# Transposing part of an MLP down-projection on TensorE: activations stand, weights stream as float32r halves

## The chip, the cores and the metric

One Trainium2 chip, all 8 cores (two dies of four). Every core runs the same program on its own tokens, and there is no communication between cores. The time is that of the slowest core in device microseconds, and the profile shown is that of the slowest core, core 0.

## The reference

A decoder trunk of two layers, width 1024, all in float32, run for a prompt of 1024 tokens (with 16 meta tokens ahead of it) and for 8 samples of 4 tokens. Each layer is a mixer (convolution and attention in layer 0, pooling in layer 1) and a squared-ReLU MLP, each with its own normalisation and residual:

```python
def sqrelu_mlp(x, w_up, w_down):
    return jnp.square(jax.nn.relu(x @ w_up)) @ w_down

x = x + sqrelu_mlp(rmsnorm(x, norm_mlp[layer]), w_up[layer], w_down[layer])
```

`w_up` is 1024 x 4096, `w_down` 4096 x 1024. The change concerns `w_down` of layer 0, output features 0 to 511.

## The kernel before

Each core has 128 prompt tokens of its own, 4 sample tokens, and in layer 0 also 15 tokens ahead of its own: 147 columns (N_L0) in layer 0, 132 (N1) in layer 1. All activations lie transposed, features on the 128 partitions and tokens along the free axis. Every weight is cut into 128x128 tiles, and `stream_tiles` (L98) fixes the one order in which TensorE uses them. Eight tiles make a block of 512 KB, two blocks one DMA of 1 MB; SyncE issues these DMAs into a ring of 12 slots (RAW_SLOTS, L72), waiting before each for the block that frees its slot (L332, L333). There are 156 blocks.

`product` (L367, its matmul in L371) is the one form of nearly all work: the weight tile stands in the array (the stationary operand), and the 147 or 132 token columns stream past it. A float32 product shows in the trace as two weight loads (PEld) and two matmul records (PE).

TensorE runs the blocks in order: input projection with attention between its blocks (`scores` L442, `turn_probs` L474, `values` L488, `values_small` L497: these use 64 rows or 64 columns of the array), output projection, up-projection 0, down-projection 0, pooling, up-projection 1, down-projection 1. `warm_up` (L583) runs bfloat16 matmuls before the first weights land.

The up-projection gives 32 hidden tiles. Pair by pair, VectorE applies the ReLU (`up_reads` L1017) and ScalarE squares into `hidden` (`square_hidden` L827). In the down-projection, `down_block` (L549), the loop over the 8 output feature blocks d is outside, that over the 32 hidden tiles k inside: 32 products accumulate one [128 features, 147 tokens] result, four weight blocks long. VectorE then scales it by the norm factor `rs2` and adds it to the residual (`down_add` L1027), and ScalarE derives from it the pooling input, the kept tail and the square for the next norm (`down0_after` L767, `keep_tail` L778; VectorE sums the squares in `add_square` L999). The norm factor comes from `mean` (L386) on TensorE and `norm` (L665) on ScalarE; `open_pair` (L523) makes TensorE wait until a PSUM bank pair has been read. Each engine runs its own instruction list in order; counters (semaphores) tie the lists together.

```python
def down_block(b, d, q, pair, n, h0):
    if q == 0 and d % 2 == 0:
        open_pair(pair)
    for i in range(BT):
        k = BT * q + i
        if d == 0 and k % 2 == 0:
            pe.wait_ge(h_ready, h0 + k // 2 + 1)
        product(b, i, PAIR_BANKS[pair] + d % 2, 0, hid[:, k, 0:n], k == 0, k == NFF - 1)
```

Of the kernel before, what the change touches and what calls it, by code (L numbers as in the profile page):

```python
# [14 lines left out]

F32, BF16 = mybir.dt.float32, mybir.dt.bfloat16
ALU = mybir.AluOpType
ACT = mybir.ActivationFunctionType
AX_X = mybir.AxisListType.X
# [2 lines left out]
P = 128  # L22
D = 1024
KC = D // P
# [38 lines left out]
B_OUT2 = B_OUT + 4  # L63
B_UP0 = B_OUT + 8
B_DN0 = B_UP0 + NFF
B_P0 = B_DN0 + 32
B_P1 = B_P0 + 1
B_UP1 = B_P1 + 1
B_DN1 = B_UP1 + NFF
BLOCKS = B_DN1 + 32  # L70
CHUNKS = BLOCKS // CB
RAW_SLOTS = 12  # L72
B_FIRST = 4
FIRST_FF = 6, 8
UP_SQUARES = 11
# [1 line left out]

PAIR_UP0, PAIR_DN0, PAIR_P, PAIR_UP1, PAIR_DN1 = 0, 16, 20, 24, 40
UP_BANKS = [0, 2, 4, 6] + [2 * (p % 3) for p in range(12)]
PAIR_BANKS = UP_BANKS + [0, 2, 0, 4] + [0, 2, 4, 6] + UP_BANKS + [0, 2, 4, 0]  # L80
CONV_BANKS = 0, 1, 2, 7
BANK_SMALL = 3

# [14 lines left out]
def stream_tiles():  # L98

    tiles = []  # L100
    for p in range(B_FIRST):
        tiles += [("in", 2 * p + i, n) for n in (16, 17, 12, 13) for i in range(2)]
    in_cols = [14, 15]
    for c in range(4):
        in_cols += [c, 4 + c, 8 + c]
    for n in in_cols:
        tiles += [("in", k, n) for k in range(KC)]
    tiles += [("out", k, d) for d in range(KC) for k in range(4, KC)]
    tiles += [("out", k, d) for d in range(KC) for k in range(4)]

    def up(layer):
        first = (B_UP0, B_UP1)[layer]
        return [(f"up{layer}", k, o) for b in range(first, first + NFF) for o, k in up_tile(b, first)]

    def down(layer):
        return [(f"down{layer}", k, d) for d in range(KC) for k in range(NFF)]

    tiles += up(0) + down(0)
    tiles += [("pool", 2 * g + k, 2 * g + e) for g in range(4) for e in range(2) for k in range(2)]
    tiles += up(1) + down(1)  # L120
    assert len(tiles) == BLOCKS * BT
    return tiles

# [9 lines left out]
def trunk_program(nc, ins, outs):  # L133
    with ExitStack() as ctx:
        def sem(name):
            return ctx.enter_context(nc.semaphore(name))
# [3 lines left out]
        def place(name, shape, dtype=F32, at=None):  # L140
            size = 2 if dtype == BF16 else 4
            for s in shape[1:]:
                size *= s
            if at is None:
                at = where[0]
                where[0] = (at + size + 31) // 32 * 32
                assert where[0] <= nc.sbuf_usable_end, (name, where[0])
            return nc.alloc_sbuf_tensor_at(name, shape, dtype, offset=at)
# [8 lines left out]
        win = place("win", [P, 2, 2, N_TIME])  # L157
        hid_at = where[0]
        hid = place("hidden", [P, NFF, N0])
        where[0] = hid_at + 4 * NFF * 2 * N_L0  # L160
        const = place("const", [P, C_COLS])
        masks = place("masks", [P, 2 * W + KSM])
        prm = place("params", [P, G_ALL + 2])
# [1 line left out]
        sinks = place("sinks", [P, N_HEADS + 2])  # L165
        nsinks = place("nsinks", [P, N_HEADS + 2])
        t_sb = place("t_sb", [P, 2, N_L0])
        s_sb = place("s_sb", [P, 2, 2, N_L0])
        sums = place("sums", [P, 2, NX])
        rs = place("rs", [P, NX])  # L170
        rs2 = place("rs2", [P, NX])
# [16 lines left out]
        def scratch(name, shape, dtype=F32):  # L188
            at = left[0]
            n = 4  # L190
            for s in shape[1:]:
                n *= s
            left[0] = (at + n + 31) // 32 * 32
            assert left[0] <= hid_at + 4 * NFF * 2 * N_L0, name
            return place(name, shape, dtype, at)

        sq_at = left[0]
# [58 lines left out]

        relu_made, h_ready, down_read = sem("relu_made"), sem("h_ready"), [sem(f"down_read{n}") for n in range(2)]
        tail_made, tail_ready = sem("tail_made"), sem("tail_ready")
        z_ready, z_read, mapped = sem("z_ready"), sem("z_read"), sem("mapped")
        y_ready = sem("y_ready")  # L260

# [21 lines left out]
            return acc[:, BANK_SMALL, R_SM * unit:R_SM * (unit + 1)].rearrange("p (t n) -> p t n", t=HEADS)[:, :, 0:n]  # L283


        DOWN0 = {B_DN0 + 4 * d + 3: d for d in range(KC)}
        DOWN1 = {B_DN1 + 4 * d + 3: d for d in range(KC)}

        def up_pairs(b, first):
# [76 lines left out]
        def _(pe):  # L366
# [182 lines left out]
            def down_block(b, d, q, pair, n, h0):  # L549

                if q == 0 and d % 2 == 0:
                    open_pair(pair)
                for i in range(BT):
                    k = BT * q + i
                    if d == 0 and k % 2 == 0:
                        pe.wait_ge(h_ready, h0 + k // 2 + 1)
                    product(b, i, PAIR_BANKS[pair] + d % 2, 0, hid[:, k, 0:n], k == 0, k == NFF - 1)

            def pool_block(b, g0):

# [29 lines left out]
            for b in range(BLOCKS):  # L590

                wait_raw(b)
                if b < B_FIRST:
                    first_products(b)
                elif b < B_OUT:
                    in_block(b)
                elif b < B_UP0:
                    out_block(b)
                elif b < B_DN0:
                    up_block(b, B_UP0, PAIR_UP0, 1, C_PRE, N_L0)  # L600
                elif b < B_P0:
                    d, q = divmod(b - B_DN0, 4)
                    down_block(b, d, q, PAIR_DN0 + d // 2, N_L0, 0)
                elif b == B_P0:
                    pe.wait_ge(pool_old_ready, 1)
                    pe.wait_ge(sums_ready[2], 1)
                    nc.tensor.matmul(acc[:, 7, 0:N_L0], mean_w[:, :], sums[:, 0, 0:N_L0], start=True, stop=False)
                    pool_block(b, 0)
                elif b == B_P1:
                    pool_block(b, 2)  # L610
                elif b < B_DN1:
                    up_block(b, B_UP1, PAIR_UP1, 3, C_OWN, N1)
                else:
                    d, q = divmod(b - B_DN1, 4)
                    down_block(b, d, q, PAIR_DN1 + d // 2, N1, NFF // 2)

                if b == 3:
                    pe.wait_ge(mean_w_ready, 1)
                    mean(0, 7, NX)
                if b == 5:  # L620
                    pe.wait_ge(const_in, 16)
                    k_stats()
                    turn_v()
                if b == 6:
                    q_stats(0)
                if b == 7:
                    q_stats(1)
                if b == 8:
                    scores()
                if b == 9:  # L630
                    scores_small()
                if b == 12:
                    turn_probs(0)
                if b == 13:
                    turn_probs(1)
                    turn_probs_small()
                if b == 14:
                    values()
                if b == 15:
                    values_small()  # L640
                if b == B_UP0 + 30:
                    mean(1, 6, N_L0)
                if b == B_UP1 + 30:
                    mean(3, 6, N1)

        @block.scalar
        def _(act):
# [17 lines left out]
            def norm(n, bank, width, power, dst):  # L665
                act.wait_ge(mean_made[n], 1)
                rsqrt(dst[:, 0:width], acc[:, bank, 0:width], width, power, rs_ready[n])
# [159 lines left out]
            def square_hidden(b, first, h0, n):  # L827

                for p in up_pairs(b, first):
                    act.wait_ge(relu_made, h0 + p + 1)  # L830
                    nc.scalar.activation(hid[:, 2 * p:2 * p + 2, 0:n], s_sb[:, (h0 + p) % 2, :, 0:n], ACT.Square)\  # L831
                        .then_inc(h_ready, 1)

            for b in range(B_UP0, BLOCKS):
                if B_UP0 <= b < B_DN0:
                    square_hidden(b, B_UP0, 0, N_L0)
                if B_UP1 <= b < B_DN1:
                    square_hidden(b, B_UP1, NFF // 2, N1)
                for n, first, c0, width in ((1, B_UP0, C_PRE, N_L0), (3, B_UP1, C_OWN, N1)):
# [2 lines left out]
                        act.wait_ge(block_done, b)  # L842
                        square_pair(n, i // 4, c0, width)
                if b == B_DN0:
                    norm(1, 6, N_L0, -1.0, rs2)
                if b in DOWN0:
                    d = DOWN0[b]
                    down0_after(d)
# [20 lines left out]
        def _(dve):  # L869
# [147 lines left out]
            def up_reads(b, first, pair0, h0, n):  # L1017

                for p in up_pairs(b, first):
                    dve.wait_ge(block_done, b + 1)  # L1020
                    if h0 + p >= 2:
# [2 lines left out]
                    nc.vector.tensor_scalar(s_sb[:, (h0 + p) % 2, :, 0:n], pair_out(PAIR_BANKS[pair0 + p], n), 0.0, None, ALU.max)\  # L1024
                        .then_inc(relu_made, 1)

            def down_add(layer, b, bank, d, n, c0, done):  # L1027

                t, x = t_sb[:, d % 2, 0:n], xT[:, d, c0:c0 + n]
                dve.wait_ge(block_done, b + 1)  # L1030
                nc.vector.tensor_tensor(t, acc[:, bank, 0:n], rs2[:, 0:n], ALU.mult).then_inc(down_read[layer], 1)  # L1031
                dve.wait_ge(down_read[layer], d + 1)
                nc.vector.tensor_tensor(x, x, t, ALU.add).then_inc(done, 1)  # L1033
                dve.wait_ge(done, d + 1)
# [101 lines left out]
            for b in range(B_UP0, BLOCKS):  # L1136
                if B_UP0 <= b < B_DN0:
                    up_reads(b, B_UP0, PAIR_UP0, 0, N_L0)
                for n, first, width in ((1, B_UP0, N_L0), (3, B_UP1, N1)):
                    i = b - first - UP_SQUARES  # L1140
                    if 0 < i < 17 and i % 4 == 1:
                        add_square_pair(n, i // 4, width)
# [131 lines left out]
```

## Time and profile before

| what | value |
|---|---|
| median of 3 runs | 331.0 us (330.71 to 331.02) |
| the profiled execution, its own time | 330.85 us |
| span of its slowest core, core 0 | 329.1 us |
| spans of its 8 cores | 326.8 to 329.1 us |
| TensorE matmul busy | 322.6 us, 98% of the span |
| VectorE, ScalarE busy | 71.2 us, 54.2 us |
| share of TensorE in the chain that ended last | 92% |

The span runs from the first to the last instruction of a core; the execution's own time has some 1.8 us around it. A matmul record in the trace is longer than the time by which it delays the next one, since matmuls are pipelined; so the pace of TensorE is read from stretches (how many records began in how many us), not from the duration of one.

### The profile page before, as it was taken

The numbers are of one execution on the slowest core, as the hardware profiler recorded it, in microseconds if no ns is written. First come the engines' busy times: TensorE is split into PE (matmuls) and PEld (weight loads), VectorE is DVE, ScalarE is ACT, GpSimd is POOL, SyncE is SP. The second block draws the span as 40 slices with busy tenths as digits, with TensorE's granted clock in tenths as the row PEclk, the third lists the DMA queues.
The fourth block names the chain that finished last, engine by engine and source line by source line (L and its number), as shares of the span: only waits on it lengthen the run. The fifth ranks groups of instructions, "written<-read, shape, count | busy, mean of one in ns | idle before, by whom it ended". The sixth has DMA issues, their size and how long they took to land.

```text
span 329.1 us, 5924 instructions; the slowest of 8 cores (326.8 to 329.1 us)
## 1 busy us (share of the span) xinstructions
PE 322.6 (98%) x2632; PEld 315.4 (96%) x2632; DVE 71.2 (22%) x212; ACT 54.2 (16%) x157; POOL 5.5 (2%) x15
## 2 busy tenths in 40 slices
PE   7989999999999999999999999999999999999995
PEld 5879897999999999999999999999999999999995
DVE  1421795311111111100111111752122110001100
ACT  2324263011111111111111111512112110000000
POOL 0000300100000000000000000000000000000000
PEclk9999999999999999999999999999999999999999
DMA  6999999998999999999877777689989989800000
GB/s 169 301 326 330 328 290 342 334 125 173 314 341 337 347 340 342 341 342 346 286 259 278 263 269 268 222 283 292 287 298 302 284 270 305 307 27 16 2 16 18
DMA packets 14777, 84.87 MB, mean 258 GB/s; under 512 B 2224, under 2 KB 3648, under 8 KB 5024
## 3 DMA queue, kind: packets, MB, share of 16 engines
q1 hardware_dynamic: 14480, 84.10, 79.9%
q8 instruction: 21, 0.34, 0.4%
q0 software_dynamic: 272, 0.39, 0.4%
q14 instruction: 4, 0.03, 0.0%
HBM read 83.72 MB, written 0.93 MB: 257 GB/s over the span
## 4 chain that ended last, share of the span: by engine, by line
PE 92%; DMA 4%; SPq 2%; issue 0%; DVE 0%; DVEq 0%
PE acc L371 89%; DMA w_raw<-in_stream 4%; SPq L307 1%; SPq L315 1%; PE acc L452 1%; PE acc L492 1%; PE acc L478 1%; PE acc L505 0%; PE acc L438 0%; SPq L320 0%; SPq L312 0%; PE acc L470 0%; PE acc L389 0%; PE acc L421 0%; PE acc L429 0%
## 5 line engine op out<-in xcount | busy, mean ns | idle before, releaser
L371 PEld LDWEIGHTS acc<-acts,w_raw 128*128 128x128 f32 x1312 | 161.0, 190 | 4.9 <-issue 1.6
L371 PE MATMUL acc<-acts,w_raw 128*128 128x147 f32 (+4 forms) x1312 | 164.8, 287 | 0.9 <-DMA w_raw<-in_stream 0.8
L371 PE MATMUL acc<-hidden,w_raw 128*128 128x147 f32 (+1 forms) x1024 | 121.9, 282 | 0.0
L371 PEld LDWEIGHTS acc<-hidden,w_raw 128*128 128x128 f32 x1024 | 121.7, 190 | 0.0
L1024 DVE TENSOR_SCALAR s_sb<-acc 128x294 f32<-128x294 f32 (+1 forms) x32 | 14.1, 448 | 88.7 <-PE acc L371 84.7
L831 ACT ACTIVATE hidden<-s_sb 128x294 f32<-128x294 f32 (+1 forms) x32 | 13.7, 436 | 97.0 <-DVE s_sb L1024 97.0
L1031 DVE TENSOR_TENSOR t_sb<-acc,rs 128x147 f32<-128x147 f32 (+1 forms) x16 | 4.8, 303 | 104.0 <-PE acc L371 104.0
L371 PE MATMUL acc<-mix,w_raw 128*128 128x147 f32 x128 | 16.2, 288 | 0.0
L371 PEld LDWEIGHTS acc<-mix,w_raw 128*128 128x128 f32 x128 | 16.1, 190 | 0.0
L658 ACT ACTIVATE acts<-residual,params 128x147 f32<-128x147 f32 (+2 forms) x20 | 7.8, 428 | 34.5 <-DVE residual L997 18.2
L772 ACT ACTIVATE pool_h<-residual,params 128x4 f32<-128x4 f32 x8 | 2.4, 296 | 49.0 <-DVE residual L1033 49.0
L587 PE MATMUL acc<-busy 128*128 128x256 bf16 x40 | 6.3, 336 | 2.1 <-DVE busy L1077 2.1
L587 PEld LDWEIGHTS acc<-busy 128*128 128x128 bf16 x40 | 4.7, 121 | 3.4 <-DVE busy L1077 2.1
L1033 DVE TENSOR_TENSOR residual<-residual,t_sb 128x147 f32<-128x147 f32 (+1 forms) x16 | 4.9, 304 | 0.6
L673 ACT ACTIVATE probs<-acc,soft 128x256 f32<-128x256 f32 x8 | 3.7, 472 | 6.7 <-DVE soft L888 6.7
L371 PE MATMUL acc<-pool_h,w_raw 128*128 128x162 f32 x32 | 4.7, 300 | 0.0
L371 PEld LDWEIGHTS acc<-pool_h,w_raw 128*128 128x128 f32 x32 | 4.5, 190 | 0.0
L997 DVE TENSOR_TENSOR residual<-residual,acc 128x294 f32<-128x294 f32 x4 | 1.8, 460 | 11.8 <-PE acc L371 11.8
L361 POOL DMA_DIRECT2D out_pool_new<-tail x1 | 0.6, 556 | 204.6 <-DVE tail L1165 204.6
L764 ACT ACTIVATE ln<-residual 128x294 f32<-128x294 f32 (+1 forms) x8 | 3.4, 419 | 0.0
L662 ACT ACTIVATE ln<-acc,params 128x296 f32<-128x296 f32 (+3 forms) x5 | 2.2, 445 | 5.9 <-PE acc L421 3.6
L773 ACT ACTIVATE pool_h<-residual,params 128x143 f32<-128x143 f32 x8 | 3.2, 399 | 0.0
(125 smaller groups left out, 100.8 us busy)
## 6 DMA issues: line engine op xcount, KB each, us to landing
w_raw<-in_stream SPq DMA_DIRECT2D x76, 1024.0 KB, 12.3
w_raw<-in_stream SPq DMA_DIRECT2D x3, 512.0 KB, 9.9
residual<-in_x_cols SPq DMA_DIRECT2D x4, 276.0 KB, 7.3
out_y_cols<-residual SPq DMA_DIRECT2D x4, 132.0 KB, 2.3
w_raw<-in_stream SPq DMA_DIRECT2D x2, 256.0 KB, 4.7
masks<-in_masks SPq DMA_DIRECT2D x1, 266.0 KB, 17.5
const<-in_const SPq DMA_DIRECT2D x1, 128.0 KB, 9.2
out_pool_new<-tail POOLq DMA_DIRECT2D x1, 76.0 KB, 5.7
```

What stands on the lines that cost most here:

```text
L307: sp.dma_start(raw_block(b), stream[b // CB, :, b % CB * BW:(b % CB + 1) * BW]).then_inc(first_in[b], 16)
L315: sp.dma_start(xT[:, 2 * i:2 * i + 2, :], ins["x_cols"][:, 2 * i:2 * i + 2, :]).then_inc(x_in[i], 16)
L371: ins_ = nc.tensor.matmul(acc[:, bank, c0:c0 + n], w, x, start=first, stop=last)
L452: ins_ = nc.tensor.matmul(scores_view(g)[:, t, :], qT[rows, t, HALO:HALO + OWN], kT[rows, 0:2 * W], start=True, stop=True)
L587: nc.tensor.matmul(acc[:, 7, 0:2 * W], busy[:, 0:P], busy[:, :], start=True, stop=True)
L658: return nc.scalar.activation(acts[:, k, c0:c0 + width], xT[:, k, c0:c0 + width], ACT.Copy, scale=gain(col + k))
L673: nc.scalar.activation(out[:, t], src[:, t], ACT.Exp, bias=s[:, NM, t:t + 1], accum_out=s[:, SM, t:t + 1])
L764: nc.scalar.activation(ln[:, 0:2 * width].rearrange("p (a n) -> p a n", a=2), xT[:, 2 * p:2 * p + 2, c0:c0 + width], ACT.Square).then_inc( ...
L831: nc.scalar.activation(hid[:, 2 * p:2 * p + 2, 0:n], s_sb[:, (h0 + p) % 2, :, 0:n], ACT.Square)\
L1024: nc.vector.tensor_scalar(s_sb[:, (h0 + p) % 2, :, 0:n], pair_out(PAIR_BANKS[pair0 + p], n), 0.0, None, ALU.max)\
L1031: nc.vector.tensor_tensor(t, acc[:, bank, 0:n], rs2[:, 0:n], ALU.mult).then_inc(down_read[layer], 1)
L1033: nc.vector.tensor_tensor(x, x, t, ALU.add).then_inc(done, 1)
```

## The change

For layer 0 and output features 0 to 511 (four of the eight feature blocks) the operands change places. The loop over k is outside. For each k the hidden tile's first 128 tokens stand, and 512 columns of weights stream into one bank (`own`, bank 7), as float32r. Hidden tile and weights are each split into a high part (ScalarE writes a float32r copy) and a low part (VectorE subtracts the high part), and three products are taken: high x high, low x high, high x low. The other 19 tokens stand as 32 columns of plain float32 (13 of them are computed twice and not used), and each of the four 128-column weight tiles streams past them into its own 32 partitions of bank 6. At the end both results are copied out of PSUM, turned back by five transposes and added to the residual for all four feature blocks at once. Features 512 to 1023 and layer 1 stay as they were. The weight ring goes from 12 to 10 slots. The diff, cut to its core (tiles and semaphores that are only declared are left out):

```diff
@@ -63,13 +63,15 @@
 B_DN0 = B_UP0 + NFF
+B_ROWS = B_DN0 + 16
 B_P0 = B_DN0 + 32
 CHUNKS = BLOCKS // CB
-RAW_SLOTS = 12
+RAW_SLOTS = 10
+SPLITS = 4
 B_FIRST = 4
...
@@ -77,7 +79,7 @@
 UP_BANKS = [0, 2, 4, 6] + [2 * (p % 3) for p in range(12)]
-PAIR_BANKS = UP_BANKS + [0, 2, 0, 4] + [0, 2, 4, 6] + UP_BANKS + [0, 2, 4, 0]
+PAIR_BANKS = UP_BANKS + [7, 7, 0, 4] + [0, 2, 4, 6] + UP_BANKS + [0, 2, 4, 0]
 CONV_BANKS = 0, 1, 2, 7
...
@@ -112,12 +114,11 @@
-    def down(layer):
-        return [(f"down{layer}", k, d) for d in range(KC) for k in range(NFF)]
-    tiles += up(0) + down(0)
+    tiles += up(0)
+    tiles += [("down0", k, d) for k in range(NFF) for d in range(4)]
+    tiles += [("down0", k, d) for d in range(4, KC) for k in range(NFF)]
     tiles += [("pool", 2 * g + k, 2 * g + e) for g in range(4) for e in range(2) for k in range(2)]
-    tiles += up(1) + down(1)
+    tiles += up(1) + [("down1", k, d) for d in range(KC) for k in range(NFF)]
     assert len(tiles) == BLOCKS * BT
...
@@ -157,7 +158,12 @@
         hid = place("hidden", [P, NFF, N0])
-        where[0] = hid_at + 4 * NFF * 2 * N_L0
+        h_hi = place("h_hi", [P, NFF, P], F32R)
+        h_lo = place("h_lo", [P, NFF, P], F32R)
+        w_hi = place("w_hi", [P, SPLITS, 4 * P], F32R)
+        w_lo = place("w_lo", [P, SPLITS, 4 * P], F32R)
+        own_rows = place("own_rows", [P, 4 * P])
+        last_rows = place("last_rows", [P, P])
         const = place("const", [P, C_COLS])
...
@@ -283,7 +294,7 @@
-        DOWN0 = {B_DN0 + 4 * d + 3: d for d in range(KC)}
+        DOWN0 = {B_DN0 + 4 * d + 3: d for d in range(4, KC)}
         DOWN1 = {B_DN1 + 4 * d + 3: d for d in range(KC)}
...
@@ -550,11 +561,39 @@
                     open_pair(pair)
+                    if b == B_ROWS:
+                        pe.wait_ge(rs_ready[1], 1)
                 for i in range(BT):
                     product(b, i, PAIR_BANKS[pair] + d % 2, 0, hid[:, k, 0:n], k == 0, k == NFF - 1)
+            def rows_block(b):
+                for half in range(2):
+                    k = 2 * (b - B_DN0) + half
+                    own, raw = acc[:, 7, :], raw_block(b)[:, 4 * P * half:4 * P * (half + 1)]
+                    if half == 0:
+                        pe.wait_ge(h_split, k // 2 + 1)
+                        pe.wait_ge(h_ready, k // 2 + 1)
+                    pe.wait_ge(w_split, k + 1)
+                    nc.tensor.matmul(own, h_hi[:, k, :], w_hi[:, k % SPLITS, :], start=k == 0, stop=False)
+                    nc.tensor.matmul(own, h_lo[:, k, :], w_hi[:, k % SPLITS, :], start=False, stop=False)
+                    nc.tensor.matmul(own, h_hi[:, k, :], w_lo[:, k % SPLITS, :], start=False, stop=k == NFF - 1)\
+                        .then_inc(half_used, 1)
+                    for d in range(4):
+                        ins_ = nc.tensor.matmul(acc[32 * d:32 * (d + 1), 6, 0:P], hid[:, k, N_L0 - 32:N_L0],
+                                                raw[:, P * d:P * (d + 1)], start=k == 0, stop=k == NFF - 1)
+                ins_.then_inc(block_done, 1)
+            def turn_rows():
+                pe.wait_ge(own_read, 1)
+                pe.wait_ge(last_read, 1)
+                for d in range(4):
+                    nc.tensor.transpose(acc[:, 2, P * d:P * (d + 1)], own_rows[:, P * d:P * (d + 1)], ident)
+                nc.tensor.transpose(acc[:, 3, 0:P], last_rows[:, :], ident).then_inc(rows_turned, 1)
...
@@ -639,7 +680,10 @@
                 if b == B_UP0 + 30:
-                    mean(1, 6, N_L0)
+                    pe.wait_ge(relu_made, 14)
+                    mean(1, 0, N_L0)
+                if b == B_ROWS:
+                    turn_rows()
                 if b == B_UP1 + 30:
...
@@ -828,12 +872,38 @@
                     act.wait_ge(relu_made, h0 + p + 1)
+                    if h0 == 0:
+                        nc.scalar.activation(h_hi[:, 2 * p:2 * p + 2, :], s_sb[:, p % 2, :, 0:P], ACT.Square).then_inc(h_high, 1)
                     nc.scalar.activation(hid[:, 2 * p:2 * p + 2, 0:n], s_sb[:, (h0 + p) % 2, :, 0:n], ACT.Square)\
                         .then_inc(h_ready, 1)
+            def high_w(k):
+                b = B_DN0 + k // 2
+                c = b // CB
+                act.wait_ge(raw_in[c % RAW_SLOTS], 16 * (c // RAW_SLOTS + (c % RAW_SLOTS >= B_FIRST // CB)))
+                if k >= SPLITS:
+                    act.wait_ge(half_used, k - SPLITS + 1)
+                nc.scalar.activation(w_hi[:, k % SPLITS, :], raw_block(b)[:, 4 * P * (k % 2):4 * P * (k % 2 + 1)], ACT.Copy)\
+                    .then_inc(w_high, 1)
+            def read_own_rows():
+                act.wait_ge(block_done, B_ROWS)
+                nc.scalar.activation(own_rows[:, :], acc[:, 7, :], ACT.Copy).then_inc(own_read, 1)
                     square_hidden(b, B_UP0, 0, N_L0)
+                if B_DN0 - 2 <= b < B_ROWS - 2:
+                    for half in range(2):
+                        high_w(2 * (b + 2 - B_DN0) + half)
+                if b == B_ROWS - 1:
+                    read_own_rows()
+                if b == B_ROWS:
+                    for d in range(4):
+                        down0_after(d)
+                        keep_tail(d)
                 if B_UP1 <= b < B_DN1:
...
@@ -842,7 +912,7 @@
                 if b == B_DN0:
-                    norm(1, 6, N_L0, -1.0, rs2)
+                    norm(1, 0, N_L0, -1.0, rs2)
                 if b in DOWN0:
...
@@ -1023,6 +1093,38 @@
                         .then_inc(relu_made, 1)
+            def low_hidden(p):
+                dve.wait_ge(h_high, p + 1)
+                dve.wait_ge(h_ready, p + 1)
+                nc.vector.tensor_tensor(h_lo[:, 2 * p:2 * p + 2, :], hid[:, 2 * p:2 * p + 2, 0:P],
+                                        h_hi[:, 2 * p:2 * p + 2, :].bitcast(F32), ALU.subtract).then_inc(h_split, 1)
+            def low_w(k):
+                b = B_DN0 + k // 2
+                dve.wait_ge(w_high, k + 1)
+                nc.vector.tensor_tensor(w_lo[:, k % SPLITS, :], raw_block(b)[:, 4 * P * (k % 2):4 * P * (k % 2 + 1)],
+                                        w_hi[:, k % SPLITS, :].bitcast(F32), ALU.subtract).then_inc(w_split, 1)
+            def read_last_rows():
+                dve.wait_ge(block_done, B_ROWS)
+                nc.vector.tensor_copy(last_rows[:, :], acc[:, 6, 0:P]).then_inc(last_read, 1)
+            def add_rows():
+                dve.wait_ge(rows_turned, 1)
+                first = rs2[:, 0:P].unsqueeze(1).to_broadcast([P, 4, P])
+                last = rs2[:, P:N_L0].unsqueeze(1).to_broadcast([P, 4, N_L0 - P])
+                nc.vector.tensor_tensor(t_rows[:, :, 0:P], acc[:, 2, :].rearrange("p (d n) -> p d n", d=4), first, ALU.mult)
+                nc.vector.tensor_tensor(t_rows[:, :, P:N_L0], acc[:, 3, 0:P].rearrange("p (d n) -> p d n", d=4)
+                                        [:, :, 32 - (N_L0 - P):32], last, ALU.mult).then_inc(down_read[0], 4)
+                dve.wait_ge(down_read[0], 4)
+                x = xT[:, 0:4, C_PRE:C_FAR]
+                nc.vector.tensor_tensor(x, x, t_rows[:, :, :], ALU.add).then_inc(x_new[2], 4)
+                dve.wait_ge(x_new[2], 4)
...
@@ -1136,6 +1238,20 @@
                     up_reads(b, B_UP0, PAIR_UP0, 0, N_L0)
+                    for p in up_pairs(b, B_UP0):
+                        if p:
+                            low_hidden(p - 1)
+                if b == B_DN0:
+                    low_hidden(NFF // 2 - 1)
+                if B_DN0 - 2 <= b < B_ROWS - 2:
+                    for half in range(2):
+                        low_w(2 * (b + 2 - B_DN0) + half)
+                if b == B_ROWS - 1:
+                    read_last_rows()
+                if b == B_ROWS:
+                    add_rows()
+                    for d in range(4):
+                        add_square(2, d, N_L0)
                 for n, first, width in ((1, B_UP0, N_L0), (3, B_UP1, N1)):
```

## Rows read from the trace of the kernel before

**Rows 1.** The page of the slowest core: span, busy time, clock in 40 slices.

```profile
span 329.1 us, 5924 instructions; the slowest of 8 cores (326.8 to 329.1 us)
...
PE 322.6 (98%) x2632; PEld 315.4 (96%) x2632; DVE 71.2 (22%) x212; ACT 54.2 (16%) x157; POOL 5.5 (2%) x15
...
PEclk9999999999999999999999999999999999999999
```

**Rows 2.** Chain that ended last, in order of time: start us, us, what.

```profile
29.29 2.03 PE acc L371 x16
...
33.82 1.93 PE acc L452 x16
35.75 2.22 PE acc L371 x16
...
45.04 0.87 PE acc L478 x8
...
51.25 1.87 PE acc L492 x8
53.12 2.23 PE acc L371 x16
55.34 1.05 PE acc L505 x16
...
138.87 66.00 PE acc L371 x528
...
266.13 59.41 PE acc L371 x528
```

**Rows 3.** Busy time in one stretch, instructions on the tile hidden alone.

```profile
core 0: us, PE busy (x) PEld busy (x) ACT busy (x), PEclk, DMA share, GB/s
140.70:172.70 32.00, 31.99 (x256) 32.00 (x257) 0.45 (x1) 1.00 0.89 307
```

**Rows 4.** Groups by line and shape: count, busy us, mean ns, idle before.

```profile
L371 PEld LDWEIGHTS acc<-hidden,w_raw 128*128 128x128 f32 x1024 | 121.7, 190 | 0.0
...
L371 PE MATMUL acc<-hidden,w_raw 128*128 128x147 f32 x512 | 64.2, 288 | 0.0
...
L371 PE MATMUL acc<-hidden,w_raw 128*128 128x132 f32 x512 | 57.8, 276 | 0.0
...
L831 ACT ACTIVATE hidden<-s_sb 128x264 f32<-128x264 f32 x16 | 6.6, 423 | 41.5 <-DVE s_sb L1024 41.5
...
L800 ACT ACTIVATE sq_x<-residual 128x552 f32<-128x552 f32 x4 | 2.6, 648 | 0.0
...
L924 DVE TENSOR_TENSOR probs<-probs,soft 128x1024 f32<-128x1024 f32 x2 | 2.4, 1224 | 0.1
...
L1049 DVE TENSOR_TENSOR z<-z,rs_time 128x324 f32<-128x324 f32 x2 | 1.0, 495 | 0.1
```

**Rows 5.** Timeline of TensorE, 6.2 to 7.9 us: the bfloat16 warm-up.

```profile
5.93 2.24 PE L587 MATMUL acc<-busy 128*128 128x256 bf16 x19
```

**Rows 6.** Lines 587, 478, 492: duration ns min/median/max.

```profile
L587 PEld LDWEIGHTS acc<-busy x40: 97/98/152, 2.1 to 8.0; 128*128 128x128 bf16 x40
...
L478 PEld LDWEIGHTS acc<-const,probs x16: 139/141/142, 44.8 to 48.4; 128*128 128x128 f32 x16
...
L492 PEld LDWEIGHTS acc<-probsT,v_rows x8: 133/137/138, 51.2 to 52.1; 128*64 128x64 f32 x8
L492 PE MATMUL acc<-probsT,v_rows x8: 592/593/643, 51.2 to 52.5; 128*64 128x512 f32 x8
```

**Rows 7.** Timeline: the first loads of line 492, and the first record behind it.

```profile
51.18 0.20 PEld L492 LDWEIGHTS acc<-probsT,v_rows 128*64 128x64 f32 x4
...
53.05 0.39 PE L371 MATMUL acc<-acts,w_raw 128*128 128x149 f32 x1
```

**Rows 8.** Timeline where the up-projection ends, 140.8 to 142 us.

```profile
140.71 1.54 PE L371 MATMUL acc<-hidden,w_raw 128*128 128x147 f32 x11
...
140.91 0.47 DVE L1024 TENSOR_SCALAR s_sb<-acc 128x294 f32<-128x294 f32 x1 [3.79 <-PE acc L371]
141.41 0.45 ACT L831 ACTIVATE hidden<-s_sb 128x294 f32<-128x294 f32 x1 [3.80 <-DVE s_sb L1024]
141.76 0.37 ACT L662 ACTIVATE ln<-acc,params 128x147 f32<-128x147 f32 x1
```

**Rows 9.** Waits (first SyncE's own queue), then DMA issues: KB, us to landing.

```profile
SPq L333 <- PE acc L371: 230.3, 63, 7.1
...
PEld acc L371 <- DMA w_raw<-in_stream: 1.5, 2, 1.3
...
w_raw<-in_stream SPq DMA_DIRECT2D x76, 1024.0 KB, 12.3
```

**Rows 10.** Timeline behind feature block 0 of the first down-projection.

```profile
172.91 0.31 DVE L1031 TENSOR_TENSOR t_sb<-acc,rs 128x147 f32<-128x147 f32 x1 [6.09 <-PE acc L371]
...
173.60 0.30 ACT L772 ACTIVATE pool_h<-residual,params 128x4 f32<-128x4 f32 x1 [6.98 <-DVE residual L1033]
173.81 0.40 ACT L773 ACTIVATE pool_h<-residual,params 128x143 f32<-128x143 f32 x1
174.11 0.31 ACT L758 ACTIVATE ln<-residual 128x147 f32<-128x147 f32 x1
174.32 0.29 ACT L780 ACTIVATE tail<-residual,params 128x19 f32<-128x19 f32 x1
```

More of the change, by code:

```diff
@@ L14 @@
 from concourse import mybir
-F32, BF16 = mybir.dt.float32, mybir.dt.bfloat16
+F32, F32R, BF16 = mybir.dt.float32, mybir.dt.float32r, mybir.dt.bfloat16
 ALU = mybir.AluOpType
@@ L167, in trunk_program @@
         t_sb = place("t_sb", [P, 2, N_L0])
+        s_at = where[0]
         s_sb = place("s_sb", [P, 2, 2, N_L0])
+        t_rows = place("t_rows", [P, 4, N_L0], F32, s_at)
         sums = place("sums", [P, 2, NX])
@@ L193, in scratch @@
             left[0] = (at + n + 31) // 32 * 32
-            assert left[0] <= hid_at + 4 * NFF * 2 * N_L0, name
+            assert left[0] <= hid_at + 4 * NFF * (N0 + 2 * P), name
             return place(name, shape, dtype, at)
@@ L258, in trunk_program @@
         tail_made, tail_ready = sem("tail_made"), sem("tail_ready")
+        h_high, h_split = sem("h_high"), sem("h_split")
+        w_high, w_split, half_used = sem("w_high"), sem("w_split"), sem("half_used")
+        own_read, last_read, rows_turned = sem("own_read"), sem("last_read"), sem("rows_turned")
         z_ready, z_read, mapped = sem("z_ready"), sem("z_read"), sem("mapped")
@@ L600, in _ @@
                     up_block(b, B_UP0, PAIR_UP0, 1, C_PRE, N_L0)
+                elif b < B_ROWS:
+                    rows_block(b)
                 elif b < B_P0:
```

## The prediction

> **What bounds the kernel now.** I read the page first: TensorE is busy in 98% of the span, and its clock is granted in full in all 40 slices [rows 1]. Then the chain that ended last, in order of time: from 21 us on it is TensorE alone, piece after piece without a gap [rows 2]. So the time is the sum of TensorE's paces, and whatever the change adds or takes there appears in full, while ScalarE and VectorE matter only where TensorE comes to wait for them.
>
> The stage in question is easily cut out: the first four feature blocks of down-projection 0 are 128 products, 256 records, and take 32.00 us [rows 3]. That is 125.0 ns a record, 1000 ns for each k (four products of two records). The second stretch gives the law of the pace: 528 records of 132 columns take 59.41 us [rows 2], 112.5 ns each. 15 columns fewer save 12.5 ns, so a float32 record costs 0.833 ns a column and 2.5 ns besides: 109 ns for 128 columns (the eight transposes of line 478 agree, 0.87 us [rows 2]) and 429 ns for 512. Weight loads of 190 ns hide behind the record before [rows 4].
>
> **The change, part by part.** *Removed:* 32.00 us of TensorE.
>
> *Added, three float32r products of 512 columns for each k.* No float32r runs here. The lower bound is bfloat16: 19 records of 256 columns lie in 2.24 us [rows 5]; without the 0.27 us that the last is shown, 18 steps of 109.3 ns, or 0.417 ns a column: 216 ns for 512. The upper bound is a float32 record, 429 ns, or two of them, 858 ns. A float32 product is two records at twice bfloat16's price, so four passes; the kernel itself now writes out three of the four high and low combinations, each with operands cut short, which is one pass. I take 216 ns, 648 ns for three.
>
> *Added, the 19 tokens.* Each of four float32 matmuls is two records of 109 ns. Do four that write different partitions run side by side? The halves of line 492 do: 8 records of 429 ns would be 3.43 us in a row and take 1.87 us [rows 2]. Four at once are not shown. I take all four (218 ns, and 20 ns for starting four streams: an estimate, since four loads of line 492, of 133 to 138 ns [rows 6], lie within 0.20 us [rows 7], of which 0.05 is the first pair's load, so that two begin within some 10 ns); the other bounds are two by two (+218 ns) and one by one (+654 ns).
>
> *Added, the change between whole array and quarters, twice for each k.* This is the term that decides. Line 492's four steps of 429 ns make 1.716 us, and the chain has 1.87: 0.154 us more. Its first record is 643 ns where the others are 593 [rows 6], so 0.050 us is the load of 64 columns that nothing hides; the other 0.10 passes before it. On the way back, 16 records of 149 columns take 2.23 us where 16 behind untiled work take 2.03 [rows 2]: 0.20 us, of which 0.10 is the unhidden load of 128 columns (the first record is 0.39 us [rows 7], others 0.29) and again 0.10 is idle. The stretch behind line 452, which uses 64 rows, has 2.22 us: the same. In line 505, four groups with 16, 128, 4 and 128 rows take 1.05 us [rows 2] for eight steps of 56 ns: 0.15 us more for each group, with no wait on another engine between them. And untiled transposes show nothing of the kind. So a change costs 95 ns, plus the next load. For 32 columns the load is half of 0.050, 27 ns. For the float32r tile on return the bounds are 105 ns (float32) and about 13 (bfloat16's load is 98 ns against 190 [rows 4, 6], 92 shorter); the load of a float32 tile in one record, before the transposes, is 141 ns [rows 6], 49 shorter: 56 ns. I take that, since float32r too has four bytes and one record. The Trainium skill ("TensorE: Matmul & The Clock Gate", Weight-path perf modes) has a fast weight load for 128 weights of any type but FP32; were float32r such a type, the sum would be 1.4 us lower, at 335.6 us, and no run here shows it.
>
> For each k: 648 + 95 + 27 + 238 + 95 + 56 = 1159 ns instead of 1000. Over 32: 37.1 us instead of 32.0, **+5.1 us** (+3.7 to +6.7 by the bounds of the load).
>
> *Added, five transposes* behind the first ordinary block: 5 x 109 ns, **+0.55 us**, with no change of tiling, as line 478 shows.
>
> *Added waits on TensorE.* Each k waits for its low weights, and everything TensorE has left is queued behind. The high copy of 512 columns is about 615 ns on ScalarE (552 take 648, 264 take 423), the difference about 690 ns on VectorE (1024 take 1224, 324 take 495) [rows 4]. Both are below 1159 and run in parallel on different k, four slots deep, so after the start they are covered; were TensorE as fast as 700 ns a k, VectorE would bound. The start isn't covered: k = 0 and 1 are prepared two blocks early, but k = 2 stands on ScalarE behind the last ReLU pair. In the trace VectorE's last ReLU starts 0.20 us after down-projection's first record and ScalarE's square 0.70 us after it [rows 8]. The new high square goes there (about 0.32 us to the next one's start), then the old square (0.35, as there), then the high copy (0.615) and the difference (0.69): about 2.75 us, where TensorE asks for k = 2 after 2 x 1.159 = 2.3. **+0.45 us**, bounds 0 and 1. From k = 3 on TensorE is the later one. ScalarE's wait for a used slot has the norm queued behind it; its result is wanted only after all 32 k. VectorE's wait for the high part has the last hidden difference behind it, wanted at k = 30.
>
> *At no cost:* the weight ring of 10 slots. SyncE waits for TensorE 230.3 us in 63 waits, and TensorE waits for weights only twice, 1.5 us, at the start [rows 9]. A chunk is now requested 18 blocks ahead, 18 x 2.0 us, and lands in a median of 12.3 us. The cover goes only if landing takes 30 us. The copies out of PSUM (0.6 us) hide behind the first ordinary block, 2.0 us. The sixteen small ScalarE operations that now come in one heap (in a block before: some 1.0 us from the first's start to the next round [rows 10], so 4 us) end before block d = 4 has work, or little after it; nothing of TensorE's waits for them until pooling, 24 us later.
>
> **Sum:** 5.1 + 0.55 + 0.45 = +6.1 us. The profiled execution has 330.85 us (the median, 331.0, is 0.15 above): 336.95, given as **337.0 us**.
>
> **Rivals.** *The changes of tiling are hidden (faster).* If loads are pulled ahead and the array needn't empty, each k is 648 + 238 = 886 ns, 28.35 us in all: -3.65 + 1.0 = -2.65, so 328.2 us. It decides from the point where both changes of a k together cost under 83 ns (1000 - 886 - 31 for the transposes and the start). Against it: all changes in the trace, into, out of and inside lines 452, 492 and 505, cost 0.15 to 0.20 us each. For it: none of them stands beside float32r, and the records around three of them carry waits. 0.12. The Trainium skill ("TensorE: Matmul & The Clock Gate", Step-by-step) says that the array's queue pulls a weight load ahead of a running matmul. By it the loads of 27 and 56 ns would vanish, 2.7 us, at 334.3 us; the rows behind line 492 disagree, as the load stands open there.
>
> *The quarters run two by two.* Only two streams at once are shown. +218 ns a k, +7.0 us: 343.9 us. 0.10.
>
> *A stream is half as fast*: float32r at float32's pace (3 x 213 ns, +20.4 us, 357.4 us), or the quarters one by one (+20.9 us, 357.9 us). Against it: the pass count and line 492. 0.07.
>
> *The change doesn't do what it says:* float32r runs as two float32 records, 3 x 858 ns: +61.6 us, 398.6 us. 0.01.
>
> **How the numbers follow.** The forecast holds 0.70, from 335.5 to 339 by the load and the start. The range, 333 to 345, adds the two by two case and loads pulled ahead: 0.80, and leaves out the hidden changes and the slow streams. About 0.2%, 0.7 us, is what a measurement of this kernel can tell from no change. Faster is the first rival, 0.10; 0.02 of that rival, a pair near 83 ns, is the same; the rest is slower, 0.88.
>
> **What would show it.** Right: 32 repeats of about 1.16 us, three float32r records 216 ns apart, an idle tenth of a microsecond, four pairs of quarter records within some 240 ns, another idle tenth; one wait of under a microsecond at k = 2; 109 ns for each transpose; rows of layer 1 as before. Wrong: steps of 429 ns between float32r records, quarter records in a row, repeats under 0.97 us, or TensorE waiting for VectorE at every k.

## The result, and the profile after

The changed kernel takes 340.62 us (median of 5 runs, 340.3 to 340.76) where the kernel before takes 331.0: ratio 1.0282, interval 1.0259 to 1.0306. The forecast was 337.0 us, in a range of 333 to 345: the sign and the range held, but of a loss of 9.6 us only 6.0 were forecast. In the runs of the experiments some cores of a chip often had a lower granted clock; times given there are those of undisturbed executions, with all eight cores at full clock, and rows, stretches and spans are of cores at full clock.

The page of the profile: TensorE is still busy nearly throughout, at a full clock.

```profile
span 337.7 us, 6286 instructions; the slowest of 8 cores (336.1 to 338.1 us)
...
PE 330.8 (98%) x2733; PEld 304.6 (90%) x2733; DVE 97.7 (29%) x256; ACT 78.8 (23%) x206; POOL 5.5 (2%) x15
...
PEclk9999999999999999999999999999999999999999
```

The busy share says nothing here: 98% before and after, though the stage contains empty stretches, because records are shown longer than they hold the array. PEld, the weight loads, fell from 96% to 90%. What happened is in the chain of core 5, in order of time (start us, us, what). Line 382 is the ordinary product, 581 to 583 are the three float32r products of one k, 586 the quarters, 595 and 596 the transposes:

```profile
138.25 2.01 PE acc L382 x16
...
140.29 0.47 DVE s_sb L1094
...
140.78 0.22 ACT h_hi L876
...
141.11 0.43 ACT hidden L877
141.54 0.53 ACT w_hi L887
...
142.10 0.70 DVE w_lo L1108
...
142.93 0.47 PE acc L581
...
144.22 0.43 PE acc L581
144.65 0.23 PE acc L582
144.88 0.23 PE acc L583
145.12 0.36 PE acc L586 x8
...
179.18 0.43 PE acc L581
...
180.43 2.20 PE acc L382 x16
182.62 0.44 PE acc L595 x4
183.06 0.11 PE acc L596
183.17 30.00 PE acc L382 x240
...
274.43 59.41 PE acc L382 x528
```

The reader is to see four things. First the start: the chain runs through the last ReLU, two squares, the high copy and the difference to the third k at 142.93. Second the period: k = 3 begins at 144.22, k = 31 at 179.18, so 28 periods of 1.249 us, where four ordinary products took 1.000 [rows 3]. Third the ends of a period: the first float32r product has 0.43 us where the second and third have 0.23, and the first ordinary block behind the quarters 2.20 where a block has 2.00. Last, everything behind is as it was: the last stretch of 528 records has 59.41 us, as in [rows 2].

From 138.25 to the end of that last stretch, 333.84, are 195.59 us; before, from 138.87 to 325.54, 186.67. That is 8.92 us of the 9.0 by which the slowest core's span grew (329.1 to 338.1). The profiled execution's own time grew by 9.45 (330.85 to 340.3); the other 0.45 us lie around the span. That part isn't shown to be the change's: in the five executions of the changed kernel the time is 1.7 to 2.6 us longer than the slowest core's span.

The groups by line and shape (count, busy us, mean ns, idle before) give the pieces:

```profile
L1108 DVE TENSOR_TENSOR w_lo<-w_raw,w_hi 128x512 fp32r<-128x512 f32 x32 | 21.8, 691 | 15.7 <-ACT w_hi L887 15.7
L887 ACT ACTIVATE w_hi<-w_raw 128x512 fp32r<-128x512 f32 x32 | 19.7, 629 | 15.2 <-PE acc L583 15.2
...
L582 PEld LDWEIGHTS acc<-w_hi,h_lo 128*128 128x128 f32 x32 | 6.0, 189 | 0.0
...
L581 PEld LDWEIGHTS acc<-w_hi,h_hi 128*128 128x128 f32 x32 | 6.0, 186 | 6.6 <-issue 4.0 <-DVE w_lo L1108 2.6
L586 PEld LDWEIGHTS acc<-w_raw,hidden 128*32 128x32 f32 x256 | 5.0, 107 | 11.7 <-issue 11.7
```

VectorE's difference takes 691 ns and ScalarE's copy 629, each then idle until the other or TensorE allows the next. The weight load of a float32r tile is 186 to 189 ns long, as long as that of a float32 tile, 190 [rows 4]. The trace calls these records float32; that they aren't shows in the copies, which write fp32r, and in their pace.

### The profile page after: what moved, and what is told of

Its sections match the earlier page's. It is cut to its first block, busy times and chain, and to the rows that moved or that the text cites. A ratio compares the mean times of both kernels' runs of the same rounds, so it can differ in the third digit from the quotient of the medians.

```text
span 337.7 us, 6286 instructions; the slowest of 8 cores (336.1 to 338.1 us)
## 1 busy us (share of the span) xinstructions
PE 330.8 (98%) x2733; PEld 304.6 (90%) x2733; DVE 97.7 (29%) x256; ACT 78.8 (23%) x206; POOL 5.5 (2%) x15
## 4 chain that ended last, share of the span: by engine, by line
PE 97%; DVE 1%; ACT 0%; issue 0%; DVEq 0%
PE acc L382 81%; PE acc L581 4%; PE acc L586 3%; PE acc L583 2%; PE acc L582 2%; PE acc L626 2%; PE acc L463 1%; PE acc L503 1%; PE acc L489 1%; PE acc L516 0%; PE acc L449 0%; PE acc L400 0%; PE acc L481 0%; DVE w_lo L1108 0%; DVE busy L1179 0%
## 5 line engine op out<-in xcount | busy, mean ns | idle before, releaser
L382 PE MATMUL acc<-hidden,w_raw 128*128 128x132 f32 (+1 forms) x768 | 90.2, 280 | 0.0
L382 PEld LDWEIGHTS acc<-hidden,w_raw 128*128 128x128 f32 x768 | 89.8, 190 | 0.2 <-issue 0.2
L1108 DVE TENSOR_TENSOR w_lo<-w_raw,w_hi 128x512 fp32r<-128x512 f32 x32 | 21.8, 691 | 15.7 <-ACT w_hi L887 15.7
L887 ACT ACTIVATE w_hi<-w_raw 128x512 fp32r<-128x512 f32 x32 | 19.7, 629 | 15.2 <-PE acc L583 15.2
L876 ACT ACTIVATE h_hi<-s_sb 128x256 fp32r<-128x256 f32 x16 | 6.7, 416 | 49.9 <-DVE s_sb L1094 49.9
L581 PE MATMUL acc<-w_hi,h_hi 128*128 128x512 f32 x32 | 15.9, 497 | 0.4 <-DVE w_lo L1108 0.4
L586 PE MATMUL acc<-w_raw,hidden 128*32 128x128 f32 x256 | 13.6, 285 | 0.0
L583 PE MATMUL acc<-w_lo,h_hi 128*128 128x512 f32 x32 | 12.7, 395 | 0.0
L582 PE MATMUL acc<-w_hi,h_lo 128*128 128x512 f32 x32 | 12.6, 393 | 0.0
L581 PEld LDWEIGHTS acc<-w_hi,h_hi 128*128 128x128 f32 x32 | 6.0, 186 | 6.6 <-issue 4.0
```

The lines of the kernel that those rows point to most:

```text
L382: ins_ = nc.tensor.matmul(acc[:, bank, c0:c0 + n], w, x, start=first, stop=last)
L581: nc.tensor.matmul(own, h_hi[:, k, :], w_hi[:, k % SPLITS, :], start=k == 0, stop=False)
L582: nc.tensor.matmul(own, h_lo[:, k, :], w_hi[:, k % SPLITS, :], start=False, stop=False)
L583: nc.tensor.matmul(own, h_hi[:, k, :], w_lo[:, k % SPLITS, :], start=False, stop=k == NFF - 1)\
L586: ins_ = nc.tensor.matmul(acc[32 * d:32 * (d + 1), 6, 0:P], hid[:, k, N_L0 - 32:N_L0], raw[:, P * d:P * (d + 1)], start=k == 0, stop=k == ...
L876: nc.scalar.activation(h_hi[:, 2 * p:2 * p + 2, :], s_sb[:, p % 2, :, 0:P], ACT.Square).then_inc(h_high, 1)
```

## The experiments

My theory after the result: all of it is TensorE's own time in the stage, for each k 693 ns for three streams, 107 for the open load behind the quarters, 264 for the quarters with their own load, and twice 94 ns of empty array. The experiments change these pieces, or what stood at nothing beside them.

**A smaller ring alone.** The kernel before, with

```diff
-RAW_SLOTS = 12
+RAW_SLOTS = 10
```

> The kernel before with a weight ring of 10 slots in place of 12, nothing else. My theory (all of the loss is TensorE's own time in the transposed stage): the time of the kernel before, 331.0 us, within 0.2%. Rival (part of the 9.6 us is the smaller ring, so TensorE waits for weights): 331.5 us or more, and waits of TensorE for the weight stream behind the first 30 us of the trace.

331.16 us, beside 330.97 and 330.99 of the kernel before on the same chip. The chain of core 0 has the whole stretch from 138.43 to 325.10, 186.67 us, to the hundredth that of the kernel before:

```profile
138.43 66.00 PE acc L371 x528
...
265.69 59.41 PE acc L371 x528
```

The ring costs nothing.

**Half the changes of tiling.** The quarters of two k, one block of weights, run together:

```diff
+GROUP_BLOCKS = 1
...
-                    for d in range(4):
-                        ins_ = nc.tensor.matmul(acc[32 * d:32 * (d + 1), 6, 0:P], hid[:, k, N_L0 - 32:N_L0],
...
+                if i % GROUP_BLOCKS < GROUP_BLOCKS - 1:
+                    return
+                for c in range(b - GROUP_BLOCKS + 1, b + 1):
+                    for half in range(2):
+                        k, raw = 2 * (c - B_DN0) + half, raw_block(c)[:, 4 * P * half:4 * P * (half + 1)]
+                        for d in range(4):
+                            ins_ = nc.tensor.matmul(acc[32 * d:32 * (d + 1), 6, 0:P], hid[:, k, N_L0 - 32:N_L0],
...
```

> The changed kernel, but the quarters of two k run behind the float32r products of both: 16 pairs of changes of tiling instead of 32, and the same products. My theory (a pair costs 94 + 27 + 94 + 107 = 322 ns of empty array and open loads): 16 x 0.32 = 5.1 us less, 335.5 us; float32r records still 231 ns apart. Rival (the cost lies in the float32r records or in the quarters themselves, or in waits for ScalarE and VectorE): no change, 340.6 us.

335.9 us. In the chain (core 2; 583 to 585 are the float32r products, 593 the quarters) sixteen quarter records take 0.57 us where eight took 0.36, and the 0.43 now comes once in two k:

```profile
140.52 0.02 issue
...
143.18 0.47 PE acc L583
...
145.38 0.43 PE acc L583
...
146.97 0.57 PE acc L593 x16
...
173.54 0.43 PE acc L583
...
175.72 2.20 PE acc L383 x16
```

From the end of the up-projection to the next ordinary block: 175.72 - 140.52 = 35.20 us, where the changed kernel has 180.43 - 140.26 = 40.17. That is 4.97 us less for sixteen pairs of changes, or 0.31 us each, but a pair costs a little more: k = 0 and 1 are done sooner here, so TensorE waits longer for k = 2, which begins at 143.18, 2.66 us into the stage, as before (142.93 - 140.26 = 2.67). Behind the start there is no such wait: from 145.38 to 173.54 are 13 periods of two k, 2.166 us each, where the changed kernel has 2 x 1.249 = 2.498: 0.33 us a pair. All products are the same, so the rival (the cost lies in them, or in waits) is out. One part of the expectation missed: the float32r records were not 231 ns apart but mostly 232 to 236, of which more below.

**The wait at k = 2.** The halves are prepared three blocks ahead on ScalarE and VectorE:

```diff
-                if B_DN0 - 2 <= b < B_ROWS - 2:
+                if B_DN0 - 3 <= b < B_ROWS - 3:
...
-                        high_w(2 * (b + 2 - B_DN0) + half)
+                        high_w(2 * (b + 3 - B_DN0) + half)
```

(and the same for `low_w`).

> The changed kernel with the weight halves prepared three blocks ahead instead of two, nothing else. My theory (the 0.42 us wait at k = 2 is only a matter of the order of ScalarE's and VectorE's work): no wait at k = 2, 340.2 us, the stage 39.95 us instead of 40.37. Rival (the preparation is late by its duration, so the wait moves to k = 3 or 4): 340.6 us.

339.82 us. The stretch from the end of the up-projection to the next ordinary block is 180.39 - 140.64 = 39.75 us, 0.42 shorter, and the chain of core 4 goes through the start on TensorE alone:

```profile
140.64 0.23 PE acc L581
...
141.69 0.43 PE acc L581
...
180.39 2.20 PE acc L382 x16
```

So the wait didn't move on. Note that the very first float32r product, behind untiled float32 work, has 0.23 us, not 0.43: the change of type alone costs nothing here.

**Nearly no changes of tiling.** The same early preparation, and the quarters of 16 k in one go (the grouping of the second experiment over eight blocks, which are freed together):

```diff
+GROUP_BLOCKS = 8
...
+                if i % GROUP_BLOCKS < GROUP_BLOCKS - 1:
+                    return
+                for c in range(b - GROUP_BLOCKS + 1, b + 1):
```

> The changed kernel with the quarters of 16 k run together, 2 pairs of changes instead of 32, and the weight halves prepared three blocks ahead instead of two, so that k = 2 needn't wait. My theory: 30 x 0.32 = 9.6 us and the wait of 0.42 us less: 330.6 us, the same as the kernel before within 0.3%; the wait at k = 2 gone. Rival one (the stage is then held by VectorE, 690 ns a k, or by weights that are freed late, in bursts of eight blocks): 332 us or more, with TensorE waiting for these. Rival two (only half of a pair's cost goes): 335.5 us.

329.88 us, with 330.97 and 330.99 of the kernel before beside it. Core 4:

```profile
139.05 2.00 PE acc L383 x16
141.05 0.23 PE acc L583
...
143.78 0.42 PE acc L583
...
145.37 0.38 PE acc L583
...
152.36 3.63 PE acc L593 x128
...
170.72 2.20 PE acc L383 x16
...
264.73 59.41 PE acc L383 x528
```

170.72 - 141.05 = 29.67 us, 10.08 less than with early preparation alone: 0.336 us for each of 30 pairs. 128 quarter records take 3.63 us, 0.22 us for a k and 0.1 for the entry. The wait at k = 2 is gone, but a little of rival one came: the first products of k = 4 and k = 6 take 0.42 and 0.38 us where 0.23 are usual, as each begins 0.15 us behind the end of VectorE's difference for it. From k = 7 on nothing waits. The whole stretch, from 139.05 to 324.14, is 185.09 us against 186.67 before. The version was run twice more for an interval:

> The kernel with the quarters of 16 k together and the earlier preparation, unchanged from the run before, for an interval on another occasion. My theory: the stage takes 29.9 us instead of 40.4, so 10.5 us less than the changed kernel and some 1.1 us (0.3%) less than the kernel before: 329.9 us. Rival (the first difference to the kernel before was scatter): 331.0 us.

> The kernel with the quarters of 16 k together and the earlier preparation once more, for an interval against the kernel before. My theory, from the stage of 29.9 us that its traces show: 329.9 us, ratio 0.9965 to the kernel before. Rival (the single undisturbed time of 329.88 us was scatter): 331.0 us, ratio 1.

Neither gave a time to set beside 329.88, so the 1.1 us have no interval. The traces settle the gain all the same: the whole stretch is 185.06 to 185.11 us on each of 14 cores in the three executions traced, and 186.67 to 186.68 on all eight of the kernel before, so 1.6 us less. The spans agree: 326.7 to 326.8 us in the mean on each of three chips, beside 328.4 to 328.6 of the kernel before.

**The float32r stream by itself.** The quarters are left out for k = 0 to 30, and so are the low weights from k = 4 on (stale ones are used instead):

```diff
-                    for d in range(4):
...
+                    if k == NFF - 1:
+                        for d in range(4):
```

> The changed kernel without the quarters for k = 0 to 30 (the 19 other tokens are left out there) and without the low weights from k = 4 on (stale ones are used), so float32r products of 512 columns run with no change of tiling between them and VectorE is nearly idle. My theory (231 ns is what such a record costs by itself): 693 ns a k, 31 x 559 ns = 17.3 us less than 340.6: 323.3 us, and the load of 128 columns is hidden inside the stream. Rival one (15 ns a record come from the changes of tiling, or from VectorE reading and writing SBUF beside it): 216 ns steps, 648 ns a k, 321.9 us. Rival two (ScalarE's copy then sets the pace): a wait of TensorE for ScalarE at every k.

The chain of core 0, where 583 is again the first of the three products and 591 the quarters of k = 31 (the other records lie between):

```profile
143.56 0.24 PE acc L583
...
162.62 0.36 PE acc L591 x8
```

From k = 4 at 143.56 to the end of k = 31 at 162.62 are 28 periods, 0.681 us each: 227 ns a stream. Neither number that I had put down was right: not 231, but far from 216 too. So some 11 of the 15 ns that I missed are the stream's own. The other 4 or more belong to the first records behind a gap, and the gap needn't be a change of tiling. In this kernel TensorE waits once for VectorE, before k = 2 (timeline of core 0):

```profile
141.94 0.47 PE L583 MATMUL acc<-w_hi,h_hi 128*128 128x512 f32 x1 [1.30 <-DVE w_lo L1113]
142.24 0.40 PE L584 MATMUL acc<-w_hi,h_lo 128*128 128x512 f32 x1
...
144.33 0.39 PE L584 MATMUL acc<-w_hi,h_lo 128*128 128x512 f32 x1
...
145.46 0.39 PE L583 MATMUL acc<-w_hi,h_hi 128*128 128x512 f32 x1
```

Nine steps from 142.24 to 144.33 are 232 ns each, the next five 226. With grouping by 16 it is the same behind the return from the quarters: on core 4 four steps from 156.26 to 157.19 are 232 ns each, the next five, to 158.32, 226. VectorE is idle during those four and works later, when 227 is the rule. In the changed kernel, with a gap in every k, no record reaches 227, and with two k to a gap hardly one. So it isn't VectorE's work that slows them; what does stays open.

The same kernel, each product in two halves of 256 columns (own banks):

```diff
+                    for c in range(0, 4 * P, 256):
+                        own, cols = acc[:, (7, 1)[c // 256], 0:256], slice(c, c + 256)
```

> As the kernel without quarters and without low weights from k = 4 on (both left out in the same way), but each float32r product in two halves of 256 columns. There a record of 512 took 227 ns where one column per clock would be 213. My theory (a column takes longer, by 6%): 256 columns take 114 to 116 ns, and the stage is as long as with 512 columns, 23.9 us. Rival one (14 ns a record besides the columns): 120 to 121 ns, the stage 1.3 us longer. Rival two (the load of 128 columns, 107 ns, no longer hides): 125 ns or more.

In the timeline of core 0 (start us, us, engine, line) ten records take 1.20 us:

```profile
149.79 0.28 PE L583 MATMUL acc<-w_hi,h_hi 128*128 128x256 f32 x1
...
150.99 0.28 PE L584 MATMUL acc<-w_hi,h_lo 128*128 128x256 f32 x1
```

120 ns for 256 columns, 227 for 512: 0.418 ns a column, as I had taken it from bfloat16, and 13 ns besides, where I had taken 2.5. My theory of slower columns fell, and the rival with a fixed amount a record stood. Two widths can't quite exclude that the load of 107 ns sets the 120; against it, ordinary float32 records of 132 columns, with loads as long, follow each other every 112.5 ns [rows 2, 4].

**The same instructions in bfloat16.** Both halves of hidden tiles and weights are kept in bfloat16, so fewer digits are computed with:

```diff
-        h_hi = place("h_hi", [P, NFF, P], F32R)
+        h_hi = place("h_hi", [P, NFF, P], BF16)
```

(and so for `h_lo`, `w_hi`, `w_lo`).

> The changed kernel with both halves of hidden tiles and weights in bfloat16 instead of float32r; the same instructions otherwise (the halves keep fewer digits). My theory (float32r has the weight load of float32, and a stream that is slower than one column per clock): loads behind the quarters 98 ns long instead of 186, so the open part falls from 107 to some 15 ns, steps 216 ns instead of 231, the two empty stretches of 94 ns stay: 1.11 us a k, 336 us. Rival one (the step of 231 ns belongs to streams of 512 columns, of any type): only the load falls, 1.16 us a k, 337.7 us. Rival two (the empty stretches are float32r's): below 1.0 us a k.

Core 0, chain, and the load from the groups by line and shape:

```profile
143.94 0.32 PE acc L581
144.26 0.21 PE acc L582
...
144.69 0.36 PE acc L586 x8
...
175.01 0.32 PE acc L581
```

```profile
L581 PEld LDWEIGHTS acc<-w_hi,h_hi 128*128 128x128 bf16 x32 | 3.1, 96 | 6.8 <-issue 6.8
```

28 periods from 143.94 to 175.01: 1.11 us each, as expected. The quarters' 0.36 didn't change. The first product's excess over the second is 0.10 us with bfloat16 and 0.20 with float32r: the load's part went, 0.1 us of empty array stayed. The whole stretch, 138.09 to 329.54, is 191.45 us where the changed kernel has 195.59: 4.1 us less for the 4.6 expected.

**Both together**, bfloat16 halves and quarters grouped by 16:

> The same with bfloat16 halves instead of float32r (the halves keep fewer digits). My theory (a record of 512 columns 216 ns instead of 227, two pairs of changes): 32 x (648 + 218) ns + 2 x 0.25 = 28.2 us for the stage, 1.7 us less than with float32r: 328.2 us, ratio 0.9915 to the kernel before. Rival (VectorE, 690 ns a k and more with the last additions, now sets the pace, as TensorE asks every 648 ns): a stage of 29.5 us or more with waits of TensorE for VectorE, 329.5 us.

Core 3, from 139.63 to 323.62:

```profile
139.63 2.00 PE acc L383 x16
141.63 0.22 PE acc L583
...
170.21 2.20 PE acc L383 x16
...
264.21 59.41 PE acc L383 x528
```

183.99 us, 2.68 less than the kernel before. The stage is 170.21 - 141.63 = 28.58 us for the 28.2 expected; the two late starts at k = 4 and 6, 0.25 us each, again 0.15 us behind the end of VectorE's difference, are what came of the rival. The forecast of 328.2 us has no time beside it, and this version computes with fewer digits.

## Why the prediction was right or wrong

*The bound and its consequence* held: TensorE is the chain before and after, and the stage's growth is the kernel's.

*The change of tiling* was the term that decides, and it held: two empty stretches of about 94 ns for each k, put down as 95, and the 27 ns load of the quarters. Grouping gives 0.33 and 0.336 us a pair; the prediction's own pieces, with the load as it proved to be, make 95 + 27 + 95 + 107 = 324. The Trainium skill ("TensorEngine Tiling (Array Packing)", Key Properties) says that changing the tiling mode drains TensorE; the grouped runs agree, with the price that they show.

*The load on return* was mis-sized: 56 ns was taken, from a float32 tile before a transpose, between bounds of 13 and 105. It measured the upper one, about 107: 186 to 189 ns long, as float32's. **+49 ns a k, 1.6 us.** The Trainium skill's fast weight load for any type but FP32 ("TensorE: Matmul & The Clock Gate", Weight-path perf modes) shows for bfloat16, 96 ns, and not for float32r, so the sum of 335.6 us that hung on it was the wrong way.

*The float32r stream* was mis-sized: 216 ns was taken, the lower bound, and 231 measured, 227 in an unbroken stream. The price for a column was right; the 2.5 ns besides were carried over from other types, and here are 13, and 4 more in the first records behind each gap. **+45 ns a k, 1.4 us.** The other bounds (429 ns, 858 ns) were far.

With both, a k is 1159 + 94 = 1253 ns, where 1249 were measured, and 32 of them make 3.0 us. TensorE's chain grew by 8.92 us where 6.1 were summed; of the 3.6 us missing in the time most of the rest lies around the span. The range held with some luck: 340.62 lies above the 335.5 to 339 that the prediction gave its own mechanism, and inside 333 to 345 only because that made room for quarters two by two, which did not occur.

*The quarters* run all four side by side: eight records in 0.36 us with the empty stretch, as summed. *The transposes*: 0.44 + 0.11 = 0.55 us, as summed. *The start*: 0.42 us measured for 0.45, at k = 2, for the reason given, since earlier preparation removes it; the terms summed there make 2.68 us, not 2.75, which alone would have given 0.36. What was costed at *nothing* cost nothing: the ring by its own run, the copies and the heap of ScalarE work by the unchanged 30.00 us of the next 240 records.

*The first rival* (hidden changes) was wrong in its condition: the changes are not hidden. Where nearly all are removed the sign is the rival's, but not its size: 329.88 us, 1.1 less than before, for 328.2. The slower stream (32 x 33 ns = 1.1 us) and the two pairs that are left (0.7 us) make up about the difference. The two by two, the one by one and the half-speed rivals did not occur.

## What to carry to other kernels

A count of columns showed a saving of 114 ns in 1000; what was lost was 320 ns at two borders in every round. So cost the borders of a tiled group (an emptied array and a load that nothing hides) before its inside, and if they are dear, collect the tiled work of many rounds. For a type that no row shows, the stream and the load are two separate unknowns: here the type was fast as a stream and slow as a load.

## What the runs showed of the hardware

A float32r record costs 0.418 ns a column and about 13 ns besides (120 ns for 256 columns, 227 for 512), a bfloat16 one of 512 columns 216. The float32r load of 128 columns is hidden behind a stream of 227 ns, and behind one of 120 as far as the runs tell, but stands open with 107 ns behind a change of tiling, bfloat16's with about 10. Four float32 quarters of 32 columns each run fully side by side: 0.22 us a group once the array is in that tiling. The first float32r steps behind a gap (four behind a return from the quarters, nine behind a wait on core 0) are 232 ns each in the mean, where 227 follow; bfloat16 steps are 215 to 216 ns there too. Why is open.
